# The second block's norm in four steps between groups of gathered rows, its transposes and first queries twelve groups later, and the expert choices in another order

## Chip, cores and metric

One core of one Trainium2 chip runs the whole program in one launch. The metric is device time in microseconds. All data are float32.

## What is computed

Two networks of depth 2 run one behind the other on 256 tokens of width 1024. The first (gated FFNs, gated linear attention, MLA) and the short convolution of the second are done when the change sets in. What matters here is the second network, of which each of two layers is

```python
x = layer_norm(ALPHA * x + gate * f, ln_g[i, 0], ln_b[i, 0])     # f: short convolution (layer 0), attention (layer 1)
shift, scale, gate = ada_mod(c, ada_w[i, 1], ada_b[i, 1])
h = x * scale + shift
f = peer_ffn(h, ...)
x = layer_norm(ALPHA * x + gate * f, ln_g[i, 1], ln_b[i, 1])

def peer_ffn(h, w_q, sub_keys, u, v):      # per token: 8 heads, 16 of 128 * 128 experts each
    q = (h @ w_q).reshape(T, 8, 2, 128)
    s = einsum('thpd,pnd->thpn', q, sub_keys)
    sv, si = top_k(s, 16)                  # best 16 of each half
    top_s, pos = top_k(all 256 sums of the two halves, 16)
    g = softmax(top_s)
    act = gelu(einsum('td,thkd->thk', h, u[idx]))
    return einsum('thk,thkd->td', g * act, v[idx])
```

## The kernel before

It is written engine by engine, with semaphores set by hand. The tokens are two blocks of 128 (b = 0 and 1). Behind the stages of the first network stands `tail`: four phases, layer 0 with b = 0 and 1, then layer 1 with b = 0 and 1. A phase has 128 expert slots per token, in 64 groups of two pairs; a pair is one expert row of u and v (8 KB) for each of the 128 tokens, gathered by an indirect DMA which GpSimd (POOL) issues (L748). Eight pairs have room in the ring, so pair n may be gathered once pair n - 8 has been used.

For each pair, `rows` on DVE (L2879) makes the dot of the row of u with h; `rows` on ACT (L1895) takes the gelu of a group's dots, multiplies with g and writes a diagonal matrix for each pair; `rows` on PE (L1447) multiplies the diagonal with the row of v and adds it up in psF. The PE instruction then frees the slot (`v_used`, on which POOL waits in L746).

Between the groups of a phase every engine advances a generator by one step, `beside[phase]`; `pause(clock, k)` in it means: not before k steps are done. In phase 0 the first four groups stand ahead of it, so the step behind group g has clock g - 4. In phase 0 the generators make the choices of the experts:

- PE: `turn_a` transposes a block's h; `query(c, b)` multiplies it with a 1 MB chunk of w_q (chunks 0 to 7, two per score unit); `scores(j, b)` gives the scores of two heads. Their results go to two PSUM banks in turn, and PE waits with a unit until ACT has copied the one before last (`open_a`, L1399).
- ACT copies these results to SBUF (`store_a`) in the same order, between its own groups, and takes the root for the layer norm (`root`) and the exponentials of the choices (`chosen_exp`). An instruction that waits holds those behind it on its engine.
- DVE: `choose(b, j)` is seven steps (top 16 of 128 twice, sums, top 16 of 256, indices, softmax). Sixth of them are the indices, which POOL awaits by count (`idx_ready` against `CHOSEN`, L738).
- SP loads the chunks: chunk n of w_q goes to the place of chunk n - 4 once the latter's query for b = 1 is done (L673 to L678), then come the first chunks of the next phase, in one queue.

Block 0 is normalised, queried and first chosen within the convolution stage. For block 1, before the change, DVE makes the norm of the convolution's output (`finish(st, 1)`, `prepare(peer8, 1)`, L2799 and L2800) right behind the dots of groups 0 to 3; PE then turns block 1's h and makes its first query (L1513 and L1514) behind `scores(1, 0)` and ahead of the rows of group 4; ACT takes the root and copies the two transposes ahead of its group 4. The choices of phase 0 follow each other on DVE from group 4 to 52, in the order (0,1), (1,0), (0,2), (1,1), (0,3), (1,2), (1,3).

Of the kernel before, what the change touches and what calls it, by code (L numbers as in the profile page):

```python
# [67 lines left out]
CHOSEN = (1, 2, 4, 6, 3, 5, 7, 8)  # L68
# [102 lines left out]
def _program(nc, ctx, a, out, stages):  # L171
# [11 lines left out]
    M = sb("M", [P, 2, 3, D])  # L183
# [624 lines left out]
    def _(pe):  # L808
# [697 lines left out]
        def first_groups():  # L1506

            for g in range(3):
                rows(0, g)
            query(2, 0)  # L1510
            rows(0, 3)
            scores(1, 0, query(3, 0))
            turned_at[1] = turn_a(h, 1)  # L1513
            query(0, 1)  # L1514

        def first_queries():

            clock = Turn()
            asked = query(1, 1)
            yield from pause(clock, 2)  # L1520
            scores(0, 1, asked)
            for n, (c, b) in enumerate(((4, 0), (2, 1), (6, 0), (4, 1), (6, 1))):
                yield from pause(clock, 7 * n + 6)
                query(c, b)
                yield from pause(clock, 7 * n + 9)
                asked = query(c + 1, b)
                yield from pause(clock, 7 * n + 10)
                scores(c // 2, b, asked)
            assert a_units.n == FIRST_UNITS
            yield from pause(clock, 57)  # L1530
            next_gate(0, late_col(8, 2))
# [202 lines left out]
    def _(act):  # L1734
# [190 lines left out]
        def query(c, b):  # L1925
            store_a(t_qT[b][c % 2], halves)
# [15 lines left out]
        def first_groups():  # L1942

            for g in range(3):
                rows(0, g)
            query(2, 0)
            rows(0, 3)
            root(1)
            query(3, 0)
            scores(1, 0)  # L1950
            turned_a(1)

        def first_queries():

            clock = Turn()
            query(0, 1)
            yield from pause(clock, 1)
            query(1, 1)
            yield from pause(clock, 3)
            scores(0, 1)  # L1960
            yield from pause(clock, 5)
            chosen_exp()
            for n, (c, b) in enumerate(((4, 0), (2, 1), (6, 0), (4, 1), (6, 1))):
                yield from pause(clock, 7 * n + 7)
                query(c, b)
                yield from pause(clock, 7 * n + 10)
                query(c + 1, b)
                yield from pause(clock, 7 * n + 11)
                scores(c // 2, b)
                yield from pause(clock, 7 * n + 12)  # L1970
                chosen_exp()
            yield from pause(clock, 47)
            chosen_exp()
            yield from pause(clock, 59)
            copy_gate(turned_half[0], 1)
# [172 lines left out]
    def _(dve):  # L2148
# [141 lines left out]
        def norm_sums(b, gate):  # L2290

            if len(gate.shape) == 3:
                link(dve.tensor_tensor(halves_of(h[:, b, :]), halves_of(psF[:, b, :]), gate, ALU.mult))
            else:
                link(dve.tensor_tensor(h[:, b, :], psF[:, b, :], gate, ALU.mult))
            link(dve.scalar_tensor_tensor(x[:, b, :], x[:, b, :], ALPHA, h[:, b, :], ALU.mult, ALU.add))
            dve.bn_stats(lnst[:, b, 0, :], x[:, b, 0:HALF])
# [35 lines left out]
        def normalise(b):  # L2333

            dve.wait_ge(conv_ln_loaded, 32)
            dve.wait_ge(var_ready, t_var.n)
            link(dve.scalar_tensor_tensor(x[:, b, :], x[:, b, :], lnag[:, b, 0:1], ln[:, 0, :], ALU.subtract, ALU.mult))
            return scaled(b, ln[:, 1, :])
# [406 lines left out]
        def conv(st):  # L2745
# [53 lines left out]
            finish(st, 1)  # L2799
            prepare(peer8, 1)  # L2800
# [95 lines left out]
        def first_choices():  # L2896

            for b, j in ((0, 1), (1, 0), (0, 2), (1, 1), (0, 3), (1, 2), (1, 3)):
                yield from choose(b, j, t_sc_first[b], SCORE_UNIT[b][j])
# [292 lines left out]
```

## Time and profile before

| | us |
|---|---|
| median of 3 runs | 2720.23 (2720.04 to 2722.36) |
| profiled execution | 2719.57, of it span 2717.8 |
| DVE busy in the span | 1910.9 (70%) |
| PE busy in the span | 2408.1 (89%) |
| gathers (q0, software_dynamic) | 670.65 MB, 60.7% of 16 engines' span |

The span is from the first to the last instruction of the profiled execution; the rest of that execution's time lies around it. Times in the views are from the span's start, in microseconds. In a row of the timeline stand start, duration, engine, line and operation, what is written and read with its shape, how many, and in brackets how long the engine had been idle before it and what ended that. Rows of PE that follow each other overlap by some 0.2 us, as matmuls are pipelined.

### The profile page before, as it was taken

How to read it: one execution, taken by the hardware profiler on the slowest of the kernel's cores; microseconds unless marked ns; L12 is line 12 of the kernel's file. 1: busy time of each engine (PE TensorE's matmuls, PEld its weight loads, DVE VectorE, ACT ScalarE, POOL GpSimd, SP SyncE). 2: the span in 40 equal slices, each digit the busy share in tenths (PEclk: the TensorE clock that was granted, in tenths of full speed). 3: DMA queues.
4: the chain of work that ended last, by engine and by line, in shares of the span. 5: the costliest groups of instructions: out<-in, count | busy, mean ns of one | idle time of the engine just before them, and what ended most of it. 6: DMA issues, size and time to landing. Idle time of an engine off the chain costs nothing.

```text
span 2717.8 us, 28928 instructions
## 1 busy us (share of the span) xinstructions
PE 2408.1 (89%) x10603; PEld 1558.0 (57%) x10603; DVE 1910.9 (70%) x4092; ACT 627.1 (23%) x1796; POOL 671.4 (25%) x698
## 2 busy tenths in 40 slices
PE   7999999999999999999998877878879778877776
PEld 6974559948974689578544424634536444432222
DVE  5876647876767577835787876677886968865444
ACT  2001210001001210000233333433333433332222
POOL 1100100100100010100343444343444444433332
PEclk9999999999999999999999999988999899989999
DMA  9875926774885268775999999999999999999997
GB/s 382 360 282 204 373 102 272 301 275 177 346 325 212 102 244 347 302 287 197 376 422 421 421 420 420 421 402 408 416 418 418 421 420 417 418 396 422 422 421 324
DMA packets 120532, 931.73 MB, mean 343 GB/s; under 512 B 15133, under 2 KB 16565, under 8 KB 20422
## 3 DMA queue, kind: packets, MB, share of 16 engines
q0 software_dynamic: 94032, 670.65, 60.7%
q1 hardware_dynamic: 26358, 259.23, 23.8%
q8 instruction: 84, 1.38, 0.2%
q14 instruction: 58, 0.48, 0.0%
HBM read 928.74 MB, written 1.09 MB: 342 GB/s over the span
## 4 chain that ended last, share of the span: by engine, by line
PE 53%; DMA 28%; DVE 11%; ACT 3%; issue 3%; SPq 1%; POOL 1%; DVEq 0%; POOLq 0%
DMA ring<-in_peer_uv_dram,lamt 26%; PE psR L1059 11%; PE psF L1461 11%; PE psF L1074 8%; PE psF L964 4%; DVE ring L2888 3%; PE psR L964 3%; PE psR L901 2%; PE psR L931 2%; PE psR L890 2%; PE psR L1486 1%; PE psF L1005 1%; PE psR L942 1%; POOL ring L748 1%; ACT small L1916 1%
## 5 line engine op out<-in xcount | busy, mean ns | idle before, releaser
L1461 PE MATMUL psF<-ring,p_diag 128*128 128x512 f32 x1792 | 869.7, 630 | 243.7 <-ACT p_diag L1922 243.3
L2888 DVE SCALAR_TENSOR_TENSOR ring<-ring,h 128x1024 f32<-128x1024 f32 x512 | 621.3, 1224 | 345.2 <-DMA ring<-in_peer_uv_dram,lamt 342.1
L748 POOL DMA_INDIRECT ring<-in_peer_uv_dram,lamt x512 | 579.2, 1131 | 969.9 <-PE psF L1461 771.5
L1461 PEld LDWEIGHTS psF<-ring,p_diag 128*128 128x128 f32 x1792 | 337.9, 198 | 706.9 <-ACT p_diag L1922 366.4
L1059 PE MATMUL psR<-hT,ring 128*128 128x256 f32 x1408 | 310.1, 379 | 1.1 <-DMA ring<-in_gu_t_dram 1.1
L1059 PEld LDWEIGHTS psR<-hT,ring 128*128 128x128 f32 x1408 | 264.7, 190 | 35.7 <-DMA ring<-in_gu_t_dram 1.3
L1913 ACT ACTIVATE small<-small 128x2 f32<-128x2 f32 x255 | 51.8, 203 | 821.8 <-DVE ring L2888 821.6
L576 POOL DMA_DIRECT2D mring<-in_mod_t_dram x80 | 42.5, 532 | 756.1 <-DVE mring L2191 756.1
L1922 ACT ACTIVATE p_diag<-ident,small 128x128 f32<-128x128 f32 x446 | 158.2, 395 | 8.3
L1916 ACT ACTIVATE small<-small,gout 128x1 f32<-128x1 f32 x510 | 122.3, 287 | 8.4
L2191 DVE SCALAR_TENSOR_TENSOR mring<-mring,M 128x1024 f32<-128x1024 f32 x96 | 113.6, 1221 | 2.9 <-DMA mring<-in_mod_t_dram 2.9
L964 PE MATMUL psF<-ring,arena 128*128 128x512 f32 x248 | 113.6, 592 | 0.0
L1783 ACT ACTIVATE arena<-psR 128x256 f32<-128x256 f32 x50 | 19.2, 384 | 397.9 <-PE psR L1059 351.9
L2876 DVE SCALAR_TENSOR_TENSOR hT<-ring,small,hT 128x1024 f32<-128x1024 f32 x62 | 79.4, 1281 | 26.9 <-ACT small L1916 26.6
L1546 PEld LDWEIGHTS psR<-hT,mring 128*128 128x128 f32 x768 | 90.0, 193 | 10.1 <-issue 10.1
L576 POOL DMA_DIRECT2D M<-in_mod_t_dram x40 | 21.2, 530 | 289.5 <-DVE M L2191 259.8
L1546 PE MATMUL psR<-hT,mring 128*128 128x128 f32 x768 | 90.3, 276 | 0.0
L964 PEld LDWEIGHTS psF<-ring,arena 128*128 128x128 f32 x248 | 47.1, 190 | 59.3 <-issue 59.3
L1751 ACT ACTIVATE h<-psF 128x1024 f32<-128x1024 f32 x12 | 12.3, 1024 | 287.5 <-DVE psF L2521 233.5
L2191 DVE SCALAR_TENSOR_TENSOR mring<-mring,p_diag 128x1024 f32<-128x1024 f32 x64 | 75.7, 1221 | 0.0
L1074 PE MATMUL psF<-hT,ring 128*128 128x128 f32 x576 | 70.3, 275 | 0.2 <-DMA ring<-in_gu_t_dram 0.2
L1074 PE MATMUL psF<-arena,ring 128*128 128x128 f32 x576 | 70.2, 275 | 0.0
(403 smaller groups left out, 3286.0 us busy)
## 6 DMA issues: line engine op xcount, KB each, us to landing
ring<-in_gu_t_dram SPq DMA_DIRECT2D x44, 2048.0 KB, 10.8
mring<-in_mod_t_dram POOLq DMA_DIRECT2D x80, 1024.0 KB, 6.4
M<-in_mod_t_dram POOLq DMA_DIRECT2D x40, 1024.0 KB, 6.6
ring<-in_down_t_dram SPq DMA_DIRECT2D x20, 2048.0 KB, 10.4
mring<-in_tail_w_dram SPq DMA_DIRECT2D x40, 1024.0 KB, 9.3
ring<-in_conv_in_t_dram SPq DMA_DIRECT2D x12, 2048.0 KB, 9.6
ring<-in_gla_in_t_dram SPq DMA_DIRECT2D x6, 2048.0 KB, 9.6
ring<-in_out_t_dram SPq DMA_DIRECT2D x6, 2048.0 KB, 10.4
```

Of the source, the lines that this page charges most:

```text
L576: eng.dma_start(half_rows[i % HALVES].rearrange("p k n -> p (k n)"), w).then_inc(m_loaded[i % HALVES], 16)
L748: pool.indirect_dma_start(out=pair(n % PAIRS), out_offset=None, in_=rows, in_offset=bass.IndirectOffsetOnAxis(ap=s_idx[:, c:c + 1], axis=0 ...
L964: return pe.matmul(product_bank(st, m), lhs, rhs, start=(p == 0), stop=(p == PAIRED - 1))
L1059: ins = pe.matmul(ps[:, part * T:(part + 1) * T], w[:, k, part * 256 + c * P:part * 256 + (c + 1) * P], hT[:, k, :], start=(k == 0), stop= ...
L1074: ins = pe.matmul(ps[:, c * P:(c + 1) * P], lhs[:, k, c * P:(c + 1) * P], rhs[:, k, :], start=(product in (1, 5) and c == k == 0), stop=(k ...
L1461: ins = pe.matmul(psF[:, b, f * HALF:(f + 1) * HALF], p_diag[:, n % PAIRS, :], row_v(n % PAIRS)[:, f * HALF:(f + 1) * HALF], start=(i == 0 ...
L1546: ins = pe.matmul(ps[:, t * P:(t + 1) * P], w[:, k, t * P:(t + 1) * P], hT[:, k, b * P:(b + 1) * P], start=(k == 0), stop=(k == KD - 1))
L1916: act.activation(p_w[:, c + s:c + s + 1], p_gel[:, c + s:c + s + 1], ACT.Copy, scale=s_g[:, b, i + s:i + s + 1]).then_inc(w_ready, 1)
L1922: act.activation(p_diag[:, c + s, :], ident[:], ACT.Copy, scale=p_w[:, c + s:c + s + 1])\
L2191: ins = dve.scalar_tensor_tensor(w[:, t, :], w[:, t, :], 1.0, cond_row[st.n >= 7], ALU.mult, ALU.mult, accum_out=dst[:, t:t + 1])
L2876: ins = dve.scalar_tensor_tensor(sums, row, p_w[:, c:c + 1], sums, ALU.mult, ALU.add)
L2888: dve.scalar_tensor_tensor(row_u(c), row_u(c), 1.0, h[:, b, :], ALU.mult, ALU.mult, accum_out=p_dots[:, c:c + 1]).then_inc(dot_done, 1)
```

## The change

The norm of block 1 leaves the place behind group 3 and is made in four steps by DVE's generator: the weighted sum behind group 4, the statistics behind group 5, the centring behind group 13 and scaling with `prepare` behind group 14; the choice (0,1) stands between them, in groups 6 to 12, and the next choice begins in group 21. The order of the choices becomes (0,1), (0,2), (1,0), (0,3), (1,1), (1,2), (1,3), and `CHOSEN` gives POOL the matching counts. On PE the turn of block 1 and its first query come behind group 15, the second query behind group 16, the scores behind 17; the later queries follow at other steps. ACT's copies, its root and its exponentials get steps that fit.

```diff
-CHOSEN = (1, 2, 4, 6, 3, 5, 7, 8)
+CHOSEN = (1, 2, 3, 5, 4, 6, 7, 8)
@@ PE
             scores(1, 0, query(3, 0))
+
+        def first_queries():
+
+            clock = Turn()
+            yield from pause(clock, 11)
             turned_at[1] = turn_a(h, 1)
             query(0, 1)
-
-        def first_queries():
-
-            clock = Turn()
+            yield from pause(clock, 12)
             asked = query(1, 1)
-            yield from pause(clock, 2)
+            yield from pause(clock, 13)
             scores(0, 1, asked)
-            for n, (c, b) in enumerate(((4, 0), (2, 1), (6, 0), (4, 1), (6, 1))):
-                yield from pause(clock, 7 * n + 6)
+            for c, b, first, second in ((4, 0, 14, 15), (2, 1, 20, 22), (6, 0, 26, 28), (4, 1, 33, 35), (6, 1, 40, 42)):
+                yield from pause(clock, first)
                 query(c, b)
-                yield from pause(clock, 7 * n + 9)
+                yield from pause(clock, second)
                 asked = query(c + 1, b)
-                yield from pause(clock, 7 * n + 10)
+                yield from pause(clock, second + 1)
                 scores(c // 2, b, asked)
@@ ACT
             rows(0, 3)
-            root(1)
             query(3, 0)
             scores(1, 0)
+
+        def first_queries():
+
+            clock = Turn()
+            yield from pause(clock, 1)
+            root(1)
+            yield from pause(clock, 7)
+            chosen_exp()
+            yield from pause(clock, 11)
             turned_a(1)
-
-        def first_queries():
-
-            clock = Turn()
             query(0, 1)
-            yield from pause(clock, 1)
+            yield from pause(clock, 13)
             query(1, 1)
-            yield from pause(clock, 3)
+            yield from pause(clock, 14)
             scores(0, 1)
-            yield from pause(clock, 5)
-            chosen_exp()
-            for n, (c, b) in enumerate(((4, 0), (2, 1), (6, 0), (4, 1), (6, 1))):
-                yield from pause(clock, 7 * n + 7)
+            for c, b, first, second, chosen in ((4, 0, 15, 16, 22), (2, 1, 22, 23, 29), (6, 0, 29, 29, 36), (4, 1, 36, 36, 43),
+                                                (6, 1, 43, 43, 50)):
+                yield from pause(clock, first)
                 query(c, b)
-                yield from pause(clock, 7 * n + 10)
+                yield from pause(clock, second)
                 query(c + 1, b)
-                yield from pause(clock, 7 * n + 11)
+                yield from pause(clock, second + 1)
                 scores(c // 2, b)
-                yield from pause(clock, 7 * n + 12)
+                yield from pause(clock, chosen)
                 chosen_exp()
-            yield from pause(clock, 47)
+            yield from pause(clock, 57)
             chosen_exp()
@@ DVE
         def norm_sums(b, gate):
 
+            weighted_sum(b, gate)
+            statistics(b)
+
+        def weighted_sum(b, gate):
+
@@
             link(dve.scalar_tensor_tensor(x[:, b, :], x[:, b, :], ALPHA, h[:, b, :], ALU.mult, ALU.add))
+
+        def statistics(b):
+
             dve.bn_stats(lnst[:, b, 0, :], x[:, b, 0:HALF])
@@
         def normalise(b):
 
+            centred(b)
+            return scaled(b, ln[:, 1, :])
+
+        def centred(b):
+
             dve.wait_ge(conv_ln_loaded, 32)
             dve.wait_ge(var_ready, t_var.n)
             link(dve.scalar_tensor_tensor(x[:, b, :], x[:, b, :], lnag[:, b, 0:1], ln[:, 0, :], ALU.subtract, ALU.mult))
-            return scaled(b, ln[:, 1, :])
@@
             for g in range(FIRST_GROUPS):
                 rows(0, g)
-            finish(st, 1)
-            prepare(peer8, 1)
@@
         def first_choices():
 
-            for b, j in ((0, 1), (1, 0), (0, 2), (1, 1), (0, 3), (1, 2), (1, 3)):
-                yield from choose(b, j, t_sc_first[b], SCORE_UNIT[b][j])
+            clock = Turn()
+
+            def chosen(b, j):
+                for _ in choose(b, j, t_sc_first[b], SCORE_UNIT[b][j]):
+                    clock.next()
+                    yield
+
+            dve.wait_ge(g_loaded[conv7.n % 2], gates_loaded[conv7.n])
+            output_done(dve, conv7, 1)
+            weighted_sum(1, M[:, conv7.n % 2, 2, :])
+            yield from pause(clock, 1)
+            statistics(1)
+            yield from pause(clock, 2)
+            yield from chosen(0, 1)
+            centred(1)
+            yield from pause(clock, 10)
+            scaled(1, ln[:, 1, :]).then_inc(x_ready, 1)
+            prepare(peer8, 1)
+            yield from pause(clock, 17)
+            for b, j in ((0, 2), (1, 0), (0, 3), (1, 1), (1, 2), (1, 3)):
+                yield from chosen(b, j)
```

## Rows read from the trace of the kernel before

**Rows 1.** The page: mean rate of the DMA engines in 40 equal slices.

```profile
GB/s 382 360 282 204 373 102 272 301 275 177 346 325 212 102 244 347 302 287 197 376 422 421 421 420 420 421 402 408 416 418 418 421 420 417 418 396 422 422 421 324
```

**Rows 2.** Windows: busy us (instructions) per engine; last three: clock, DMA share, GB/s.

```profile
1336.00:1356.00 20.00, 19.64 (x99) 13.28 (x100) 19.62 (x65) 8.60 (x28) 7.04 (x6) 1.00 0.82 307
...
1356.00:1600.00 244.00, 210.81 (x724) 110.34 (x723) 203.92 (x588) 87.63 (x259) 104.16 (x91) 0.96 1.01 421
...
1440.00:1460.00 20.00, 13.78 (x51) 8.08 (x52) 12.53 (x46) 4.51 (x16) 4.47 (x5) 0.83 1.02 424
```

**Rows 3.** The same in short windows, around the stall and at the first gather.

```profile
1337.00:1338.00 1.00, 1.00 (x12) 1.00 (x10) 1.00 (x8) 0.96 (x3) 0.00 (x0) 1.00 0.75 295
...
1339.00:1340.00 1.00, 1.00 (x11) 1.00 (x10) 1.00 (x3) 0.02 (x1) 0.00 (x0) 1.00 0.00 0
...
1341.00:1342.00 1.00, 1.00 (x4) 0.44 (x3) 0.96 (x8) 0.90 (x4) 0.00 (x0) 1.00 0.98 147
...
1290.00:1292.00 2.00, 2.00 (x20) 2.00 (x19) 1.82 (x7) 0.00 (x0) 0.90 (x1) 1.00 0.88 209
```

**Rows 4.** Timeline of the issues: POOL's gathers, SP's chunk loads.

```profile
1288.60 1.02 POOL L748 DMA_INDIRECT ring<-in_peer_uv_dram,lamt  x1 [147.09 <-DVE lamt L2851]
...
1327.64 1.99 POOL L748 DMA_INDIRECT ring<-in_peer_uv_dram,lamt  x1 [6.13 <-PE psF L1461]
...
1342.16 0.94 POOL L748 DMA_INDIRECT ring<-in_peer_uv_dram,lamt  x1 [11.20 <-PE psF L1461]
...
1340.20 7.33 SPq L671 DMA_DIRECT2D mring<-in_tail_w_dram  x2
```

**Rows 5.** Timeline of ACT and PE from group 3 to group 4.

```profile
1324.19 0.20 ACT L1913 ACTIVATE small<-small 128x2 f32<-128x2 f32 x1
...
1334.82 0.59 ACT L1843 ACTIVATE hT<-psR 128x512 f32<-128x512 f32 x1
...
1325.38 3.70 PE L1461 MATMUL psF<-ring,p_diag 128*128 128x512 f32 x8 [1.51 <-ACT p_diag L1922]
...
1333.13 1.16 PE L1442 MATMUL psR<-macc,M 128*128 128x128 f32 x8 [0.47 <-ACT M L1843]
1334.12 0.60 PE L1424 MATMUL psR<-ident,h 128*128 128x128 f32 x4
...
1336.36 3.81 PE L1486 MATMUL psR<-hT,mring 128*128 128x128 f32 x32 [0.73 <-ACT hT L1843]
...
1340.01 3.60 PE L1461 MATMUL psF<-ring,p_diag 128*128 128x512 f32 x8
1343.44 3.73 PE L1486 MATMUL psR<-hT,mring 128*128 128x128 f32 x32
```

**Rows 6.** Timeline of DVE: norm of block 1, then group 4's first dot.

```profile
1320.37 1.22 DVE L2295 TENSOR_TENSOR h<-psF,M 128x1024 f32<-128x1024 f32 x1
...
1322.88 0.69 DVE L2297 BATCH_NORM_STATS2 small<-x 128x6 f32<-128x512 f32 x1
...
1327.33 0.16 DVE L2350 RECIPROCAL small<-small 128x1 f32<-128x1 f32 x1 [1.52 <-ACT small L1882]
...
1331.32 1.22 DVE L2888 SCALAR_TENSOR_TENSOR ring<-ring,h 128x1024 f32<-128x1024 f32 x1
```

**Rows 7.** Timeline of DVE: choice (0,0), its first two steps and its end.

```profile
1272.45 0.87 DVE L2814 MAX8 gains<-M 128x8 f32<-128x128 f32 x4 [10.65 <-ACT M L1843]
...
1275.57 0.87 DVE L2814 MAX8 gains<-M 128x8 f32<-128x128 f32 x4
...
1289.13 0.19 DVE L2860 TENSOR_TENSOR gout<-gains,small 128x32 f32<-128x32 f32 x1
```

**Rows 8.** L748, gathers from issue to landing, in 1288:1321 and then 1356:1400.

```profile
DMA to landing us min/median/max: 5.8/9.6/13.5
...
DMA to landing us min/median/max: 10.9/12.5/14.1
```

**Rows 9.** Timeline of PE: a group's rows behind a long wait.

```profile
1446.22 5.80 PE L1461 MATMUL psF<-ring,p_diag 128*128 128x512 f32 x8 [6.26 <-ACT p_diag L1922]
```

More of the change, by code:

```diff
@@ L1947, in first_groups @@
             rows(0, 3)
-            root(1)
             query(3, 0)
             scores(1, 0)
-            turned_a(1)
         def first_queries():
             clock = Turn()
+            yield from pause(clock, 1)
[3 more added lines that the diff above has]
+            yield from pause(clock, 11)
+            turned_a(1)
             query(0, 1)
-            yield from pause(clock, 1)
+            yield from pause(clock, 13)
             query(1, 1)
-            yield from pause(clock, 3)
+            yield from pause(clock, 14)
             scores(0, 1)
-            yield from pause(clock, 5)
-            chosen_exp()
-            for n, (c, b) in enumerate(((4, 0), (2, 1), (6, 0), (4, 1), (6, 1))):
-                yield from pause(clock, 7 * n + 7)
+            for c, b, first, second, chosen in ((4, 0, 15, 16, 22), (2, 1, 22, 23, 29), (6, 0, 29, 29, 36), (4, 1, 36, 36, 43),
+                                                (6, 1, 43, 43, 50)):
+                yield from pause(clock, first)
                 query(c, b)
-                yield from pause(clock, 7 * n + 10)
+                yield from pause(clock, second)
                 query(c + 1, b)
-                yield from pause(clock, 7 * n + 11)
+                yield from pause(clock, second + 1)
                 scores(c // 2, b)
-                yield from pause(clock, 7 * n + 12)
+                yield from pause(clock, chosen)
                 chosen_exp()
-            yield from pause(clock, 47)
+            yield from pause(clock, 57)
             chosen_exp()
```

## Prediction

> **What bounds the kernel now.** I read the page's 40 slices first. From the 20th slice on the gathers of the expert rows move 400 to 422 GB/s, nearly always [rows 1]: the second half of the kernel is bound by DMA, so only a stretch in which the DMA engines move less than that can be won or lost. Then the windows by stage. From 1356 to 1600 us DMA moves 421 GB/s at a share of 1.01 [rows 2]; I take that as the full rate. One pair is 128 rows of 8 KB, 1.05 MB, so 2.49 us at that rate, and a group of two pairs 4.98 us. In the 20 us from 1336 to 1356 the rate is 307 GB/s [rows 2]: 20 x (1 - 307/421) = 5.4 us lost by bytes. That is all that phase 0 loses once the gathers are in stride, and 5.4 us is 0.2% of 2720.23 us, about what a measurement of this kernel can tell from no change.
>
> The microsecond windows show the hole: 295 of 421 GB/s from 1337 to 1338, so full until about 1337.7 (I take 1337.8), nothing at 1339, traffic again at 1341 [rows 3]. The issues say why: one gather at 1327.64 (another follows it), the next at 1342.16, 11.20 us later behind PE; the traffic from 1341 is two chunk loads that SP issued from 1340.20 on [rows 4]. A gather needs one of eight slots, a slot comes free when PE has used its row, and PE does group 4 only at 1340.01 [rows 5]. Read upwards from there: PE did the first query of block 1 (1336.36), which waited for ACT's copies of the transposes (1334.82 and one more), which waited for the block's norm on DVE. That norm runs from 1320.37 on, and group 4's first dot stands behind it at 1331.32 [rows 6]. So two things hold group 4: about 11.0 us of norm on DVE, and one turn plus one query (1334.12 to 1340.01, 5.9 us) on PE and ACT [rows 5].
>
> **Removed from the hole.** Once both go, what is late next for group 4? Its dots can be done before 1326, since the last dot of group 3 ended at 1320.4 when the norm began and pairs land every 2.49 us. The chain that stays is scores(1,0): behind a query PE runs its scores at 1333.13, ACT copies them, and ACT's next instruction starts at 1334.82 [rows 5]. From ACT's gelu to PE's rows took 1325.38 - 1324.19 = 1.19 us for group 3, so group 4 starts on PE at 1336.0 instead of 1340.01, and the gather follows it by 1342.16 - 1340.01 = 2.15, at 1338.15. ACT needs no table load there, because root(1), which took the gelu table away, now comes after group 5.
>
> The first gather was issued at 1288.60, and the window from 1290 has a share of 0.88 and 209 GB/s [rows 3, 4]: traffic starts some 1.64 us after an issue, and its ramp loses 2 x (1 - 209/421) - 0.24 = 0.8 us. So the hole becomes 1337.8 to 1339.8, 2.0 us, plus 0.8 for the ramp, plus an estimated 0.4 for the thin queue behind it: 3.2 us of the 5.4 stay. The term is a **gain of 2.2 us**, with bounds 0 (the hole only changes its cause) and 5.4. The Trainium skill (DMA: Bandwidth & Descriptors, section Latency and other measured facts) puts the first byte of a transfer issued from GpSimd at about 1 us; the trace has 1.64 here, and by the page the gain would be 2.8. Against it stands one row: the issue at 1327.64 took 1.99 us where that at 1342.16 took 0.94 [rows 4], so the restart may come 1.05 later, which leaves 1.2. The Trainium skill (SBUF — State Buffer, section SBUF: two separate sides) has a reason for such an issue, a port that DVE and GpSimd hold in turn for a whole instruction; it speaks against a norm that now stands between groups with gathers in flight, though the dots beside every other gather read SBUF in the same way.
>
> **The norm itself.** The same DVE instructions come back in groups 4, 5, 13 and 14. The weighted sum takes 1322.88 - 1320.37 = 2.5 us; statistics and centring 1327.33 - 1322.88 less 1.52 of waiting for ACT's root = 2.9, which I split into 1.6 and 1.3; scaling and preparing 1331.32 - 1327.33 = 4.0 [rows 6]. A group leaves DVE 4.98 - 2 x 1.22 = 2.5 us beside its dots. Groups 4 and 5 fit. A choice takes 1272.45 to 1289.3, 16.9 us in seven steps, 2.4 each, the longest over 3 [rows 7]; groups 6 to 12 fit on average, and at group 14 the 4.0 us exceed the room by 1.5. The ring covers that: a gather lands 12.5 us after its issue in the steady stretch, and 5.8 at the least when the queue is short [rows 8], so 6.7 us of queued transfers stand between a late slot and an idle DMA. Priced at nothing; without that cover it would be 1.5.
>
> **The order of the choices.** (0,2) now goes ahead of (1,0), and CHOSEN follows. By counting steps, the second quarter's indices are ready in group 11 and wanted when the slots of group 12 come free; the third in 26, wanted after 28; the fourth in 40, wanted after 44; block 1's are wanted in phase 1. The last choice ends in group 62 instead of 52. No gather waits; cost nothing. root(1) and the first chosen_exp move on ACT, with the same number of table loads.
>
> **Turn and first queries.** What left groups 3 to 6 comes back in groups 15 to 20, and there (4,0) follows at once: one turn, four queries and two scores in six groups. On PE a query takes 1340.01 - 1336.36 = 3.65, rows 1343.44 - 1340.01 = 3.43, scores 1334.12 - 1333.13 = 0.99 [rows 5]. With 0 where PE starts the rows of group 15: rows to 3.4; four transposes (0.60) and then, as from 1334.82 to 1340.01, 5.2 for the copies and the query, to 9.2; ACT stores it before it may do group 16, about 0.3 + 1.19, so rows 16 start at 10.7. Then rows and query to 17.8, rows and scores to 22.2, rows and query to 29.3, again to 36.4, rows and scores to 40.8: group 21. DVE's next choice, (0,2), waits for just those scores: copied at 41.4, first step 3.12 [rows 7], two dots 2.4, ACT 1.19, so PE starts group 22 at 48.1. DMA in seven groups takes 34.9, and 5.0 more for the two 1 MB chunk loads which the first two queries release: 39.9. The ring is 8.2 us behind against 6.7 of cover: **a loss of 1.5 us**. Bounds: 0 (the cover at its largest landing time, 14.1 - 5.8 = 8.3), and 3.6 if PE, idle for some 4 us before group 22, comes back at the lower level of its clock, 1.2 GHz: in the 20 us from 1440, with a mean granted clock of 0.83 [rows 2], one group's rows after 6.26 us of waiting took 5.80 instead of 3.70 [rows 5, 9], 2.1 more. Queued behind PE there are the rows of the next groups, and behind them the gathers.
>
> **Sum.** 2.2 - 1.5 = 0.7 us. The profiled execution is 2719.57 us, its span 2717.8 and 1.8 around it; the median of the runs is 0.66 higher. 2719.57 - 0.7 = 2718.9, in terms of the median **2719.5 us**. Everything after phase 0 keeps its order; its own dips, as in the slices with 402, 408 and 396 GB/s [rows 1], move along with it.
>
> **Rivals.**
> First, the burst is hidden and the hole nearly closes: gain 2.2 to 5.4, 2718.0 to 2714.8 us. For it: the chunk loads arrive just as PE falls behind. Against it: the chain through scores(1,0) ends at 1336.0, whatever DVE does.
> Second, the change doesn't do what it says: the restart stays where it was since something else holds group 4, and the burst costs its 1.5: 2721.7 us. For it: in before the slots were held by two waits at once, and a third may stand behind them. Against it: the rows name none.
> Third, slower: the new hole sits at groups 21 to 35. DVE idles for the late scores and then has no room to catch up, since dots and steps make 2.4 + 2.4 = 4.8 of 4.98 us per group. With the queue empty each further query lengthens its group by 3.65 - (4.98 - 3.43) = 2.1 us of idle DMA. Counting the three that bring no load in time, q(2,1), q(6,0) and q(7,0): 1.5 + 6.3 - 2.2 = 5.6, 2725.8 us, and 2727.9 with one group at the lower clock. It decides once gathers in groups 22 to 35 land about 5.8 us after their issue. For it: DVE is busy 203.92 of 244 us from 1356 to 1600, and that includes the loads' time [rows 2]. Against it: four 1 MB loads come behind q(2,1) and q(3,1), 10 us in which DVE and PE catch up.
>
> **How the numbers follow.** Forecast 0.42, first rival 0.23, second 0.18, third 0.17. The range takes in the bounds of the hole and of the burst and most of the third rival: 2714.8 to 2727.0. Faster by over 0.2% means below 2714.8, which needs the whole hole to go: 0.08 out of the first rival. Slower by over 0.2%, above 2725.7, is 0.15 out of the third. Within 0.2% is the rest, 0.77.
>
> **What would show it.** Right: the gather after the first sixteen is issued about 4 us earlier, at some 1338 us, with PE's group 4 at 1336 and no DMA traffic for about 2 us before; DVE waits for ACT in group 21 for some 9 us; issue to landing falls towards 6 us around groups 20 to 23 and comes back after the four loads. Wrong: a DMA share below 0.95 for more than 4 us between groups 15 and 30 (the burst is dearer), a share of 1.01 right through (cheaper), a gather waiting for DVE's indices (the choices' order costs), or a different loss behind phase 0.

## The result, and the profile after

After the change the median is 2724.89 us (20 runs, 2721.29 to 2731.19), before it is 2720.66 us (20 runs, 2716.99 to 2725.26). The ratio is 1.0015 with a 95% interval of 1.0009 to 1.0021: slower by 4.2 us, with 2.4 to 5.7 in the interval. The forecast was 2719.5 us, no change that can be told; the time lies within the forecast's range, but the kernel has become slower by more than the noise.

The page of the changed kernel gives the mean rate of the DMA engines in 40 equal slices (68.1 us each), to be held against [rows 1]:

```profile
GB/s 382 362 283 203 360 104 261 313 274 170 342 326 216 100 249 341 308 282 199 385 419 387 421 421 421 421 407 419 415 412 416 421 419 418 419 399 422 421 421 325
```

The 20th slice, which holds group 4, has risen from 376 to 385. The 22nd, which had 421, has 387: a new loss sits between 1430 and 1498 us. The dips of before in the 27th and 28th slice (402 and 408) are shallower, 407 and 419.

The windows below are 40, 60, 40 and 240 us long, from 30 us behind the first gather of each execution: 1288.60 us before, 1291.74 after. They are aligned on that gather because its time differs between executions of kernels that are the same up to there (1287.75 to 1291.74 in the eight traces told of here). Columns as in [rows 2], the engines in the order PE, PE's weight loads, DVE, ACT, POOL; first the kernel before, then the one after.

```profile
1318.60:1358.60 40.00, 37.03 (x197) 25.48 (x197) 35.33 (x89) 14.50 (x41) 12.89 (x11) 1.00 0.92 366
1358.60:1418.60 60.00, 54.07 (x200) 28.97 (x198) 51.84 (x157) 23.13 (x68) 27.66 (x25) 1.00 1.01 421
1418.60:1458.60 40.00, 32.81 (x120) 18.46 (x121) 28.95 (x88) 13.16 (x39) 12.41 (x12) 0.87 1.01 422
1458.60:1698.60 240.00, 198.75 (x610) 98.55 (x610) 180.25 (x433) 83.86 (x259) 106.16 (x93) 0.98 1.01 420
```

```profile
1321.74:1361.74 40.00, 35.04 (x133) 19.39 (x131) 31.38 (x84) 13.42 (x41) 16.78 (x15) 1.00 0.94 384
1361.74:1421.74 60.00, 48.78 (x193) 27.44 (x193) 37.13 (x66) 20.21 (x64) 22.76 (x20) 1.00 1.01 422
1421.74:1461.74 40.00, 35.96 (x133) 19.98 (x132) 30.79 (x93) 13.49 (x41) 15.54 (x14) 0.91 0.94 358
1461.74:1701.74 240.00, 199.49 (x654) 103.01 (x654) 194.43 (x521) 85.30 (x257) 107.31 (x89) 0.96 1.01 421
```

By bytes against 421 GB/s, the first window lost 40 x (1 - 366/421) = 5.2 us before and 3.5 after: the hole at group 4 gave 1.7 us back. The third lost nothing before and 40 x (1 - 358/421) = 6.0 after. This window is where the time went: groups 21 to 25.

That is 6.0 - 1.7 = 4.3 us more lost than before. How these 4.3 us stand to the 4.2 of the medians must be said, since it is not one sum. In the two traces the last gather comes 1401.12 us behind the first before and 1403.27 after, so the whole tail is longer by only 2.2 us. The packets of the two traces, added up, say where the difference lies: up to 410 us behind the first gather, the end of the fourth window, the kernel after loses 3.8 us more, and from there on 1.6 us less. On the other hand the first gather of the profiled execution after came 3.1 us later than that of before, in a part that the change doesn't touch. Of the tail the traces show 2.2 us; the interval of the medians begins at 2.4.

**The hole at group 4.** Timeline after, POOL's two gathers around the hole, then ACT and PE, to be held against [rows 4, 5]:

```profile
1332.90 1.86 POOL L748 DMA_INDIRECT ring<-in_peer_uv_dram,lamt  x1 [0.70 <-PE psF L1461]
1341.81 0.94 POOL L748 DMA_INDIRECT ring<-in_peer_uv_dram,lamt  x1 [7.05 <-PE psF L1461]
...
1337.87 0.60 ACT L1845 ACTIVATE M<-psR 128x512 f32<-128x512 f32 x1 [1.25 <-PE psR L1442]
1338.36 0.20 ACT L1915 ACTIVATE small<-small 128x2 f32<-128x2 f32 x1
...
1328.92 3.70 PE L1461 MATMUL psF<-ring,p_diag 128*128 128x512 f32 x8 [1.51 <-ACT p_diag L1924]
...
1339.55 5.85 PE L1461 MATMUL psF<-ring,p_diag 128*128 128x512 f32 x13 [1.72 <-ACT p_diag L1924]
```

DMA in the microseconds behind that issue:

```profile
1342.00:1343.00 1.00, 1.00 (x3) 0.38 (x2) 0.96 (x2) 0.97 (x3) 0.76 (x1) 1.00 0.04 16
1343.00:1344.00 1.00, 1.00 (x4) 0.43 (x3) 1.00 (x3) 1.00 (x1) 0.47 (x1) 1.00 0.61 98
```

From PE's rows of group 3 to those of group 4 were 14.63 us before [rows 5]; now they are 10.63. ACT's copy of scores(1,0) is what comes last, at 1337.87, and its gelu follows at once, without a table load.

**The burst.** PE from the rows of group 15 (1389.36) to those of group 22:

```profile
1389.36 3.70 PE L1461 MATMUL psF<-ring,p_diag 128*128 128x512 f32 x8 [2.58 <-ACT p_diag L1924]
...
1400.04 3.70 PE L1461 MATMUL psF<-ring,p_diag 128*128 128x512 f32 x8 [1.51 <-ACT p_diag L1924]
...
1407.15 3.60 PE L1461 MATMUL psF<-ring,p_diag 128*128 128x512 f32 x8
...
1429.82 3.60 PE L1461 MATMUL psF<-ring,p_diag 128*128 128x512 f32 x8
1437.39 13.69 PE L1461 MATMUL psF<-ring,p_diag 128*128 128x512 f32 x24 [3.97 <-ACT p_diag L1924]
```

With 0 at 1389.36 group 16 starts at 10.7, 17 at 17.8, 21 at 40.5 and 22 at 48.0; forecast were 10.7, 17.8, 40.8 and 48.1. DVE and ACT at the end of it:

```profile
1420.99 1.23 DVE L2903 SCALAR_TENSOR_TENSOR ring<-ring,h 128x1024 f32<-128x1024 f32 x1 [1.26 <-DMA ring<-in_peer_uv_dram,lamt]
...
1430.65 0.88 DVE L2829 MAX8 gains<-M 128x8 f32<-128x128 f32 x4 [8.43 <-ACT M L1845]
...
1433.78 1.23 DVE L2903 SCALAR_TENSOR_TENSOR ring<-ring,h 128x1024 f32<-128x1024 f32 x1
```

DVE stands 8.43 us (forecast: some 9) for the scores of (0,2), which ACT copies at 1430.02; the dots of group 22, whose pairs wait in the ring, come only at 1433.78. Five-microsecond windows over the end of the burst, columns as above:

```profile
1425.00:1430.00 5.00, 5.00 (x23) 3.09 (x23) 0.00 (x0) 1.65 (x6) 1.58 (x2) 1.00 0.97 369
1430.00:1435.00 5.00, 3.42 (x8) 1.15 (x7) 4.28 (x23) 0.60 (x1) 2.21 (x3) 1.00 0.96 342
1435.00:1440.00 5.00, 2.61 (x3) 1.17 (x4) 4.93 (x18) 1.38 (x5) 0.00 (x0) 0.62 0.98 380
1440.00:1445.00 5.00, 5.00 (x10) 2.11 (x9) 4.90 (x17) 1.38 (x5) 1.80 (x2) 0.70 0.62 198
1445.00:1450.00 5.00, 4.93 (x12) 2.00 (x11) 4.93 (x11) 1.38 (x5) 3.07 (x4) 1.00 0.93 338
1450.00:1455.00 5.00, 5.00 (x37) 4.22 (x36) 4.83 (x12) 1.38 (x5) 2.34 (x2) 1.00 1.00 398
```

Three things stand here. The hole proper, from 1440 to 1450, loses 5 x (1 - 198/421) + 5 x (1 - 338/421) = 3.6 us. The windows on either side of it lose 2.3 us more although their busy share is 0.96 to 1.00. And PE's granted clock falls once PE has stood 3.97 us ahead of group 22.

The packets in the traces show most of what those 2.3 us are. A gather's rows come in packets of 8 KB, which take 0.31 us at the median. Of 545 that start between 1425 and 1440 in the kernel before none takes over 0.45 us; of 666 in the kernel after 42 do, up to 1.49 us, and what they take beyond 0.31 adds up to 1.5 us on each of the 16 engines. The same 15 us lose 2.0 us by bytes. The long ones come in clusters where a gather starts: 15 of the 28 that start from 1429 to 1430, some 1.6 us behind this issue:

```profile
1427.65 0.95 POOL L748 DMA_INDIRECT ring<-in_peer_uv_dram,lamt  x1 [4.34 <-PE psF L1461]
```

An engine with a long packet counts as busy, so the share doesn't show it. Why the packets at a gather's start take longer was not measured. The gathers from issue to landing, in 1412:1436, first before, then after:

```profile
DMA to landing us min/median/max: 13.0/16.3/18.9
```

```profile
DMA to landing us min/median/max: 6.4/8.5/11.3
```

### The profile page after: what moved, and what is told of

Same layout as the page of the kernel before. It is cut to its first block, busy times and chain, and to the rows that moved or that the text cites. A ratio compares the mean times of both kernels' runs of the same rounds, so it can differ in the third digit from the quotient of the medians.

```text
span 2723.1 us, 28929 instructions
## 1 busy us (share of the span) xinstructions
PE 2411.1 (89%) x10603; PEld 1562.5 (57%) x10603; DVE 1909.9 (70%) x4092; ACT 626.5 (23%) x1796; POOL 695.2 (26%) x698
## 4 chain that ended last, share of the span: by engine, by line
PE 56%; DMA 25%; DVE 11%; ACT 3%; issue 3%; POOL 1%; SPq 1%; DVEq 0%; POOLq 0%
DMA ring<-in_peer_uv_dram,lamt 24%; PE psF L1461 12%; PE psR L1059 11%; PE psF L1074 8%; PE psF L964 4%; DVE ring L2903 3%; PE psR L964 3%; PE psR L901 2%; PE psR L1486 2%; PE psR L931 2%; PE psR L890 2%; POOL ring L748 1%; PE psR L942 1%; PE psR L1560 1%; PE psF L1005 1%
## 5 line engine op out<-in xcount | busy, mean ns | idle before, releaser
L748 POOL DMA_INDIRECT ring<-in_peer_uv_dram,lamt x512 | 602.6, 1177 | 948.3 <-PE psF L1461 740.9
```

The lines of the kernel that those rows point to most:

```text
L748: pool.indirect_dma_start(out=pair(n % PAIRS), out_offset=None, in_=rows, in_offset=bass.IndirectOffsetOnAxis(ap=s_idx[:, c:c + 1], axis=0 ...
```

## The experiments

Theory at the start (A): the third window's 6.0 us are the burst's. PE's dense turn and four queries make the scores of (0,2) late, DVE stands in front of them with finished pairs behind, and the ring drains. The rivals were that a part of the order alone does it (B: queries anywhere in phase 0 cost as much), that the clock of PE after the pause does it (C), and that PE's work alone does it, whatever DVE waits for (D). The four kernels of this first group shared 33 runs of the kernel before, median 2721.55 us.

### Two queries cut to an eighth

```diff
@@ PE, query(c, b) of phase 0
+            last_k = 1 if b == 0 and c in (4, 5) else KD
...
-                for k in range(KD):
+                for k in range(last_k):
...
```

> The changed kernel with one of eight contraction steps in the queries (4,0) and (5,0) of block 0 (the other seven are left out, so the choice (0,2) and the half of (0,2)'s heads are made from partial scores): about 3.2 us less of PE in group 18 and again in group 19, 6.4 us in all, and everything else as in the changed kernel. Theory A (the first queries, squeezed into groups 15 to 20, make the choice (0,2) and then PE late and open a new hole of 5.9 us at group 22): DVE's wait in group 21 falls from 8.4 to some 2 us, the DMA rate from 1420 to 1460 goes back to about 421 GB/s, and the time is that of before less 1.7 us (2719), ratio 0.9994. Rival B (the norm in steps and the new order of the choices cost DVE time that PE's load has nothing to do with): as the changed kernel, 2725, ratio 1.0015.

Measured: 2719.24 us, ratio 0.9994 (0.9984 to 1.0003). The third window:

```profile
1420.22:1460.22 40.00, 34.88 (x130) 19.30 (x129) 33.38 (x103) 14.74 (x46) 15.60 (x14) 0.96 1.01 421
```

```profile
DVE gains L2830 <- ACT M L1846: 3.7, 1, 3.7
```

The second fence is a line of DVE's waits in 1400:1450 (us in total, times, the longest). The wait of 8.4 us has become 3.7, and the 6.0 us are gone to the last one; the second window, 421 before, has 415 here, 0.9 us. The tail is 1.9 us shorter than that of before, about what the hole gives. So the burst is the whole of the loss in this window, and some 6 us less of it on PE (two queries of 3.6, cut to an eighth) are enough.

### PE kept awake through its pause

```diff
@@ PE, behind the scores of a pair of later queries
+                if (c, b) == (4, 0):
+                    yield from pause(clock, 17)
+                    keep_awake(16)
```

> The changed kernel with 16 small matmuls of the identity into an unused PSUM bank behind the rows of group 21, while PE would wait for DVE's late dots: 4 us of PE work in a pause of 4 us, no other change. What is asked is the part of PE's clock in the new hole. Theory A with the clock as one term of three (1.5 of hole, 2.1 of clock, 2.3 of thin queue): three groups of rows behind the pause take 10.3 us instead of 13.5, the granted clock from 1435 to 1445 is 1.00 instead of 0.62 and 0.70, and the time falls by about 2 us, to 2722.8, ratio 1.0008. Rival C (the lower clock is the whole cost): it falls by 5.9 to 2719, 0.9994. If the clock costs nothing, since DVE is late anyway: 2725, 1.0015.

Measured: 2724.11 us, ratio 1.0011 (1.0002 to 1.0020). The third window:

```profile
1420.22:1460.22 40.00, 37.01 (x165) 22.49 (x164) 30.66 (x93) 13.39 (x41) 16.37 (x14) 1.00 0.96 371
```

and, from the timeline, PE's rows of groups 22 to 24:

```profile
1435.96 3.70 PE L1461 MATMUL psF<-ring,p_diag 128*128 128x512 f32 x8 [0.40 <-ACT p_diag L1927]
1440.34 3.70 PE L1461 MATMUL psF<-ring,p_diag 128*128 128x512 f32 x8 [0.68 <-ACT p_diag L1927]
1445.96 3.70 PE L1461 MATMUL psF<-ring,p_diag 128*128 128x512 f32 x8 [1.91 <-ACT p_diag L1927]
```

The granted clock is 1.00 instead of 0.91, every group's rows take 3.70, and DVE's wait is the same 8.5 us. The loss is 40 x (1 - 371/421) = 4.8 instead of 6.0: in this window the lower clock cost 1.2 us by bytes. With the clock at full the three groups still need 13.7 us from the first start to the last end, as the 24 matmuls did in the kernel after, since groups 23 and 24 now wait for ACT, that is for DVE's dots. C falls as the main cause; by these bytes the clock is a fifth of it. In time nothing came back: the tail is 2.3 us longer than that of before, in the kernel after 2.2, and the times of the two kernels can't be told apart by their intervals. So the 1.2 us are shown for this window of one execution, and not for the kernel.

### DVE's choice without its wait

```diff
@@ DVE, choose
-            yield from top16(sc[:, 4 * j:4 * j + 4, :], s_sv, s_si, 4)
+            yield from top16(t_sc_first[0][:, 4:8, :] if sc is None else sc[:, 4 * j:4 * j + 4, :], s_sv, s_si, 4)
@@ DVE, chosen(b, j)
-                for _ in choose(b, j, t_sc_first[b], SCORE_UNIT[b][j]):
+                sc, unit = t_sc_first[b], SCORE_UNIT[b][j]
+                if (b, j) == (0, 2):
+                    sc, unit = None, SCORE_UNIT[0][1]
+                for _ in choose(b, j, sc, unit):
```

> The changed kernel in which the choice (0,2) takes the scores of (0,1) once more and so doesn't wait for its own (its indices are then not the reference's); PE and ACT do all their work at the same places. What is asked is which of the two is late, DVE by its wait or PE by its queries. Theory A with DVE's wait as the trigger: the choice starts in group 21 without the 8.4 us of wait, PE comes to the rows of group 22 some 4 us earlier (44 instead of 48 us behind group 15), it doesn't pause and keeps its clock, and of the 5.9 us at most 1.5 stay: 2719 to 2720.5, ratio 0.9994 to 1.0000. Rival D (PE's backlog alone empties the ring): the hole stays, 2723.5 to 2725, 1.0010 to 1.0015.

Measured: 2720.72 us, ratio 0.9996 (0.9987 to 1.0005). The third window:

```profile
1417.75:1457.75 40.00, 40.00 (x173) 24.22 (x172) 32.83 (x98) 13.86 (x43) 19.52 (x17) 1.00 1.00 403
```

PE has all of its work and is busy for the whole 40 us; DVE waits for no score. The loss is 40 x (1 - 403/421) = 1.7 of the 6.0. So 4.3 us hang on DVE's wait for scores that PE makes late, with the stand of PE and the lower clock that follow from it (the granted clock is 1.00 here), and 1.7 on PE's burst as such. 1.7 is about what the prediction had for the whole burst. D falls.

### The burst spread

The norm's last two steps go into the steps of choice (0,1), behind groups 6, 7 and 9, and the turn with the first query five groups earlier; the later queries and ACT's copies follow. ACT's part of the edit and the removed steps of the norm are left out below.

```diff
@@ DVE
-                for _ in choose(b, j, t_sc_first[b], SCORE_UNIT[b][j]):
+                for n, _ in enumerate(choose(b, j, t_sc_first[b], SCORE_UNIT[b][j])):
+                    if (b, j) == (0, 1):
+                        if n == 0:
+                            centred(1)
+                        if n == 1:
+                            scaled(1, ln[:, 1, :]).then_inc(x_ready, 1)
+                        if n == 3:
+                            prepare(peer8, 1)
...
-            yield from pause(clock, 17)
+            yield from pause(clock, 16)
@@ PE (turn and query(0, 1), query(1, 1), scores(0, 1), then the later ones)
-            yield from pause(clock, 11)
+            yield from pause(clock, 6)
...
-            yield from pause(clock, 12)
+            yield from pause(clock, 8)
...
-            for c, b, first, second in ((4, 0, 14, 15), (2, 1, 20, 22), (6, 0, 26, 28), (4, 1, 33, 35), (6, 1, 40, 42)):
+            for c, b, first, second in ((4, 0, 11, 13), (2, 1, 19, 21), (6, 0, 25, 27), (4, 1, 32, 34), (6, 1, 39, 41)):
```

> The changed kernel with the rest of the norm brought forward: centring behind the first step of the choice (0,1) in group 6, scaling in group 7, the preparing of h in group 9, so that block 1 is turned in group 10 and the same four queries and two scores have nine groups instead of six; the choice (0,2) then starts in group 20 with its scores at hand. Theory A: no hole at group 22 and the short hole at group 4: 2719, ratio 0.9994; up to 2721 (1.0001) if DVE, late by some 5 us in groups 6 to 9, empties the ring there. Rival B: the steps on DVE cost what they cost, 2725 or more, 1.0015.

Measured: 2720.24 us, ratio 0.9997 (0.9988 to 1.0006). The third window:

```profile
1418.21:1458.21 40.00, 34.36 (x132) 18.82 (x130) 33.05 (x97) 13.69 (x41) 19.99 (x16) 1.00 1.01 421
```

All queries are done, and nothing is lost; DVE has no wait on ACT in 1400:1450, and the gathers of the third window take 14.8 us at the median from issue to landing, where those of the kernel with PE awake took 8.4 in its own. The tail is 2.8 us shorter than that of before. So the same queries need not cost anything: their density does. B falls. As a kernel this is not better than before by more than can be measured.

### The norm left where it was

The kernel before, with PE's and ACT's part alone moved (ACT's is left out here):

```diff
@@ PE, first_queries
             scores(1, 0, query(3, 0))
+
+        def first_queries():
+
+            clock = Turn()
+            yield from pause(clock, 2)
             turned_at[1] = turn_a(h, 1)
             query(0, 1)
-
-        def first_queries():
-
-            clock = Turn()
+            yield from pause(clock, 4)
             asked = query(1, 1)
-            yield from pause(clock, 2)
+            yield from pause(clock, 5)
             scores(0, 1, asked)
```

> The kernel before with only PE's and ACT's part of block 1 moved: its two transposes and first query come behind group 6, the second query and the scores three groups later; the norm stays on DVE right behind group 3, the root stays on ACT ahead of group 4, and the choices keep their old order. Nothing is left out. Theory (the hole at group 4 was held by PE's turn and query, and the norm on DVE alone would be hidden as well as the change hides it): group 4's dots start at 1331.3 as in before, two dots of 1.22, a reload of gelu on ACT of 1.3 and 1.19 from gelu to PE put PE's group 4 at about 1336.3, so the restart comes some 3.5 to 4 us earlier, as in the changed kernel: the distance between the gathers around the hole falls from 14.5 to 10.6 to 11.2 us, the first stretch (30 to 70 us behind the first gather) moves 380 to 390 GB/s instead of 366, and with no burst later the ratio is 0.9990 to 0.9997. Rival (the norm had to move): DVE, 11 us late at group 4 and with choices in every later group, holds groups 5 to 10; the first stretch stays at 355 to 370 GB/s, and the ratio is 1.0000 to 1.0010.

Measured: 2721.17 us against 2721.37 for before (15 runs), ratio 1.0001 (0.9992 to 1.0010). Timeline around group 4:

```profile
1331.64 1.22 DVE L2891 SCALAR_TENSOR_TENSOR ring<-ring,h 128x1024 f32<-128x1024 f32 x1
...
1334.64 0.60 ACT L1845 ACTIVATE M<-psR 128x512 f32<-128x512 f32 x1 [1.25 <-PE psR L1442]
1335.25 1.28 ACT L1915 ACT_TABLE_LOAD   x1
1336.55 0.20 ACT L1915 ACTIVATE small<-small 128x2 f32<-128x2 f32 x1
...
1337.75 13.30 PE L1461 MATMUL psF<-ring,p_diag 128*128 128x512 f32 x24 [3.15 <-ACT p_diag L1924]
...
1327.95 1.99 POOL L748 DMA_INDIRECT ring<-in_peer_uv_dram,lamt  x1 [6.12 <-PE psF L1461]
...
1341.80 0.94 POOL L748 DMA_INDIRECT ring<-in_peer_uv_dram,lamt  x1 [10.53 <-PE psF L1461]
```

and a window of the same kernel, behind PE's start of group 4:

```profile
1338.00:1340.00 2.00, 2.00 (x3) 0.92 (x4) 1.97 (x6) 0.00 (x0) 0.00 (x0) 0.50 0.12 41
```

The numbers are those of the rival (13.85 us between the gathers, 345 GB/s in the first stretch), but its cause is not there: the dots of group 4 start at 1331.64, as the theory had it, and are done by 1334. What comes late is ACT, which after the copy of the scores must load gelu again, 1.28 us, because the root took its table away. The expectation had this load, but behind the dots; it stands behind the copy of scores(1,0), which ends at 1335.24, so PE starts group 4 at 1337.75 where 1336.3 was expected. And PE has then stood 3.15 us and goes on at half its clock (0.50, the 1.2 GHz level, in the window): from its start to the gather it takes 4.05 us instead of the 2.15 of before. In the kernel after PE had stood 1.72 us at the same place, the clock was 1.00 in 1341:1342, and the gather followed by 2.26. So what brought the restart forward was the turn off PE, and the root off ACT ahead of group 4, with the norm; the norm's time on DVE is not what decides at this place.

### A ring with fewer slots

Open by then was why 4 or 5 us are lost beyond the forecast, and with it the 2.3 us in windows where the engines are nearly always busy. This kernel asks it without any burst, in phase 1.

```diff
@@ POOL
                 pool.wait_ge(v_used, by_tensor(n - PAIRS + 1))
+            behind = PAIRS - (1 if 144 <= n < 176 else 2 if 176 <= n < 208 else 3 if 208 <= n < 240 else 0)
+            if behind < PAIRS:
+                pool.wait_ge(v_used, by_tensor(n - behind + 1))
```

> The kernel before with one more wait of POOL in its second phase: pair n may be gathered once pair n - 7 has been used (pairs 144 to 175), then n - 6 (176 to 207), then n - 5 (208 to 239), instead of n - 8; each of the three stretches is 32 pairs, 80 us at the full rate. Nothing is left out. It measures what a ring with less queued in it costs, with no burst and no pause of PE. Theory (the queue loses rate before it is empty): with 7 slots landing falls to about 10 us and the rate stays at 415 to 421 GB/s; with 6 it falls to about 7.5 us, still above the 5.8 that the prediction took for the end of the cover, and the rate is already 380 to 410 GB/s, with a busy share of 0.95 or more; with 5 it is 330 to 360 GB/s. The sum is some 20 us, a ratio of 1.006 to 1.010. Rival (the prediction's: the cover holds until landing is 5.8 us): with 8 slots a slot's round takes 19.9 us, of which landing takes 12.5, so 7.4 lie elsewhere; with landing at 5.8 a round is 13.2 us, 5.3 pairs. So 7 and 6 slots move 421 GB/s, 5 slots 397: some 5 us in all, a ratio of 1.001 to 1.003.

Measured: 2751.79 us (2 runs), ratio 1.0111 (1.0092 to 1.0129). Windows from issue to issue of pairs 144, 176, 208 and 240, so 8, 8 and 8 slots in the kernel before:

```profile
1679.02:1778.86 99.84, 84.36 (x456) 61.75 (x454) 72.68 (x123) 41.82 (x127) 37.17 (x32) 0.95 1.01 420
1778.86:1870.47 91.61, 69.55 (x220) 36.01 (x218) 68.62 (x93) 27.64 (x80) 38.35 (x32) 0.83 1.00 407
1870.47:1961.92 91.45, 79.09 (x294) 43.48 (x293) 74.01 (x217) 30.40 (x93) 34.71 (x33) 0.96 1.00 408
```

and with 7, 6 and 5 slots:

```profile
1679.24:1782.88 103.64, 86.34 (x457) 62.19 (x455) 75.72 (x128) 42.89 (x131) 38.84 (x32) 0.95 1.00 409
1782.88:1889.73 106.85, 74.80 (x230) 37.93 (x230) 70.43 (x102) 29.18 (x87) 38.70 (x32) 0.84 0.96 380
1889.73:2001.78 112.05, 86.68 (x316) 48.26 (x316) 75.15 (x222) 28.82 (x88) 34.88 (x32) 0.91 0.85 319
```

The gathers of these three stretches, from issue to landing:

```profile
DMA to landing us min/median/max: 8.6/13.8/17.6
...
DMA to landing us min/median/max: 5.8/10.3/19.3
...
DMA to landing us min/median/max: 5.5/7.9/11.6
```

The prediction's reading of the cover would have given 421, 421 and 397 GB/s; 409, 380 and 319 were measured, and the three stretches are 3.8, 15.2 and 20.6 us longer than with eight slots. Some of it comes back behind them: by the medians 30.4 us stay, where the theory said some 20 and the rival 5. The rival falls, and the theory was too mild: it had 415 to 421 for seven slots, and 330 to 360 for five.

The first stretch shows it most plainly. With seven slots no gather landed under 8.6 us, so by the shortest landing time the queue was never empty, and yet 103.64 x (1 - 409/421) = 3.0 us are lost there by bytes where eight slots lose 0.2. Its end, from 1760 to 1782.88, moves 390 GB/s at a busy share of 1.00, the same microseconds of the kernel before 415 at 1.01. Long packets are again the larger part: of its gathers' 8 KB packets 81 of 4268 take over 0.45 us, with eight slots 16 of 4214, and what they take beyond 0.31 is 2.6 us on each engine against 0.4. With six slots the median is still 10.3, but the shortest is 5.8: the queue's depth swings within a stretch, and its mean hides the short moments. Other work stands beside the gathers here (choices, chunk loads), so the three rates hold for this kernel and this place; that one pair less in the queue already costs something does not hang on that.

## Why the prediction was wrong

**The hole at group 4: right.** The gather behind the hole was forecast 4.0 us earlier, at 1338.15 on the clock of before; it comes at 1341.81 - 3.14 = 1338.67, with PE's group 4 at 1336.41 (forecast 1336.0). The gain is 1.7 us by bytes (5.2 to 3.5), forecast 2.2; the remaining loss of 3.5 was put at 3.2. The first three experiments leave this place as in the kernel after, and their first windows move 390, 388 and 389 GB/s, a gain of 2.1 to 2.3 us: so much do single executions differ. The issue that restarts the ring took 0.94 us, the same as before [rows 4], though DVE was working beside it; issues of 1.85 and 1.86 us stand next to it, but not in a place that sets the restart. The reason for caution, the port between DVE and GpSimd that the Trainium skill describes (SBUF — State Buffer, section SBUF: two separate sides), is thus not seen at this issue, and no run here shows what made the longer ones long. Behind the issue at 1341.81 the trace has a share of 0.04 from 1342 to 1343 and 0.61 in the next microsecond, so traffic from about 1343.4 on, 1.6 us behind it, as the row of before had it. The Trainium skill (DMA: Bandwidth & Descriptors, section Latency and other measured facts) has about 1 us to the first byte of a GpSimd transfer, by which the hole would be an estimated 0.6 us shorter; the measurement decides.

**The norm between the groups, and the order of the choices: right.** 422 GB/s in the second window cover PE's groups 9 to 19, with the end of the choice (0,1), whose softmax is done at 1372.78, and the last two steps of the norm; the earlier steps of that choice stand beside the hole at group 4, in the first window. From 1340 to 1700 POOL waits for PE's slots alone, never for DVE's indices.

**The schedule of the burst: right**, to 0.3 us at every group, with DVE's wait of 8.43 us. PE's group 22 starts at 48.0 instead of 48.1.

**What that schedule costs: wrong, and this is the step that failed.** "The ring is 8.2 us behind against 6.7 of cover: a loss of 1.5 us" became 6.0, beyond the bound of 3.6. The lateness was right, its price was not, in three places:

- *The cover.* Landing time of 12.5 us less the shortest one, 5.8, was taken as lateness that costs nothing. The run with fewer slots shows that the rate falls before that: 3.0 us lost while no gather landed under 8.6. The 2.3 us that the kernel after loses at shares of 0.96 to 1.00 are mostly of the same kind, by their long packets and by landing times of 6.4 us at the least and 8.5 at the median. It is the emptied queue that costs, and not a stand as such: in the kernel before PE stands 6.26 us ahead of a group's rows [rows 9], with gathers ahead of it that take 16.3 us from issue to landing (chunk loads stand between them), and the DMA engines lose nothing there (424 GB/s [rows 2]). The bound "cover at its largest landing time" leaned the wrong way.
- *The clock.* The 2.1 us of PE at 1.2 GHz stood only in the bound. The profile of before had such a wait with such a clock in it [rows 2, 9], the prediction had PE idle for 4 us, and it came (3.97 us, clock 0.50): it belonged in the sum, at the most at the 1.2 us that keeping PE awake gave back by bytes in this window; that the kernel's time has them is not shown.
- *The way back.* The sum ended with the start of group 22. There, 24 matmuls (three groups) took 13.5 us up to the next query where 10.3 would do at full clock, and awake PE waits for DVE instead, since DVE comes out of its wait with dots and choice steps that nearly fill each group: 4.83 to 4.93 us of each 5 from 1435 to 1455. The prediction had this for its third rival and not for its forecast.

The three overlap, as the runs show: taking DVE's wait away gives back 4.3 of 6.0, keeping PE awake 1.2, and thinning two queries all of it. How the 4.3 divide between the drained queue and DVE's way back was not separated.

**The rivals.** The first had the hole nearly close: it didn't, for the reason given, the chain through scores(1,0). The second fell with the gather at 1341.81. The third had the right side and the right engine, DVE idle and then without room, and nearly the size (2725.8), but in the wrong place and by another sum: it put the loss at the later queries, up to group 35, and those cost nothing (421 GB/s in the fourth window, from group 26 or so on); all of it lies at groups 21 to 25. Its condition, gathers that land about 5.8 us after their issue, held for a moment only: the shortest in 1436:1460 took 5.7, the median 8.7.

**Behind phase 0: not decided.** It was put at nothing, and the kernel after loses 1.6 us less there than before. But by the same count, from 410 us behind the first gather on, the five kernels with the changed order lose 10.4 (the kernel after) to 12.4 us, and the two with the old order 12.0 (before) and 11.8: one execution of each, so the 1.6 us can be scatter. What repeats is a shift. From 410 to 700 us behind the first gather the old order moves 412 GB/s in both its traces and the changed one 414 to 416; from 700 to 1000 us it is 419 in both against 416 and 417. Which order of loads and gathers does that was not followed.

**What stays open.** Of the 4.2 us between the medians the tail explains 2.2 by its traces (one execution of each), and its first 410 us alone 3.8. That the medians' difference hangs on the burst is shown by the ratios: that of the kernel after has an interval from 1.0009 up, while those of the three kernels without DVE's long wait (two queries cut, the early choice, the burst spread) end at 1.0003, 1.0005 and 1.0006. The other experiments agree with their tails within the intervals: in the last gather -1.9, +2.3, -1.6, -2.8 and +1.7 us for the first five kernels in the order told, by their ratios -1.6, +3.0, -1.1, -0.8 and +0.3. Whether the 3.1 us by which the tail of after started later belong to the kernel or to that execution, one trace can't tell.

## What to carry to other kernels

A queue of prefetches is no account from which lateness is paid in full and free until the last microsecond: price what it holds from a stretch or a run in which it holds less, and take the first pair that is missing as costing something already. A wait for a result that another engine makes in a burst can cost more than the part of it that the queue doesn't cover, since whatever is queued behind it must then be made up in a schedule without room; here taking the wait away gave back 4.3 of 6.0 us. So move the consumer behind the burst or thin the burst, before counting what the burst itself takes. And where a forecast has PE standing for some microseconds, its clock behind that stand belongs in the bounds at least.

## What the runs showed of the hardware

Three stands of PE ahead of a group's rows, two of them with the lower level of its clock behind it: 1.72 us (granted clock 1.00), 3.15 us (0.50) and 3.97 us (0.50 in 1438:1439). At 0.50 the gather that waits for the group's first pairs came 4.05 us behind the start of its rows, and at full clock 2.15 and 2.26.

The DMA engines' busy share says little about the rate when the queue is short: 342 GB/s at a share of 0.96 and 369 at 0.97 in the kernel after, 380 over 107 us at 0.96 in the one with six slots, against 421 at 1.01 with the ring full. Bytes, not the share, tell the loss; the prediction's sign, "a DMA share below 0.95 for more than 4 us", came (0.62 and 0.93 from 1440 to 1450), but by the share alone 2.3 us of the 6.0 would be missed. Part of it are packets at a gather's start that take up to 1.49 us instead of 0.31: 42 of 666 in the kernel after, none of 545 in the kernel before.
